# Attention worked by four heads: score pairs on row halves, biases on four row strips, values on column halves, heads written turned

## The diff under test

Attention goes by sixteen quads (mixer and query block, four heads). Heads lie in pairs, one on array rows 0 to 63 and one on rows 64 to 127, in place of one padded head each. For A, B and D four matmuls first lay the bias (B: the rotary part, 32 rows) into four banks, one on each strip of 32 rows; the scores of the heads are added on the row halves. C takes its distance bias from a mask per head, so it has no bias matmul. The forget gates are made on all 128 partitions, 32 for each head, and the loads that spread their rows go. Probabilities of up to four heads are turned into one bank. The values are stationary, 64 columns each, two heads in the two column halves, and the turned probabilities move: heads come out by features, pairs of heads on 128 partitions. The reciprocals of the sums are spread to that layout by four matmuls (broadcast stationary, identity moving) and copied by ScalarE, and VectorE multiplies them into the place from which the output projection reads. The turn of the whole block is gone; the output projection of a query block waits for that block alone. The first quad's scores are issued ahead of the last turns of the modulation rows. A band mask for four heads and four rows are loaded in each layer, in place of six row loads and eight of the gates.

```diff
@@ -91,6 +93,12 @@
     if g == "C":
         return (0, P) if i == 0 else ((i - 1) * P, 2 * P)
     return 0, P * (i + 1)
+
+
+def turn_jobs(g, i):
+
+    per = max(1, SEQ // keys(g, i)[1])
+    return [list(range(h, min(h + per, HEADS))) for h in range(0, HEADS, per)] if per < 4 else [list(range(HEADS))]
 
 
...
+    jobs += [(("S", u), "dve") for u in range(HEADS)]
     jobs += [(("mod", 1), "dve")]
-    n = len(UNITS)
-    jobs += [(("S", u), "dve") for u in range(3)]
-    for u in range(n):
-        jobs += [(("T", u), "act" if u % 2 else "dve")]
-        if u + 3 < n:
-            jobs += [(("S", u + 3), "dve")]
-    jobs += [(("mT", k), "act" if k % 2 else "dve") for k in range(KT)]
+    for q, quad in enumerate(QUADS):
+        if q + 1 < len(QUADS):
+            jobs += [(("S", u), "dve") for u in range(HEADS * (q + 1), HEADS * (q + 2))]
+        jobs += [(("T", q, j), "dve" if j % 2 else "act") for j in range(len(turn_jobs(*quad)))]
+        if q > 0:
+            jobs += [(("R", q - 1), "act")]
+    jobs += [(("R", len(QUADS) - 1), "act")]
...
+    rows = slopes[4:, None] * pos[None, :]
+    window = np.stack([window - 8 * slope * dist for slope in slopes[:4]], axis=1).reshape(P, 8 * P)
...
+    qA, kA = part(8, 2), part(10, 2)
+    qBn, qBr, kBr, kBn = part(12, 2), part(14), part(15), part(17, 2)
+    decay, softplus, positive, spare = part(16), part(17), part(18), part(19)
+    qC, kC, qD, kD = part(20, 2), part(22, 2), part(24, 2), part(26)
+    windowh, alibi = part(27, 2).rearrange("p a n -> p (a n)"), part(29)
...
+    rows_of = [tring[:, n, :] for n in range(4)] + [late[:, n * SEQ:(n + 1) * SEQ] for n in range(4)]
+    share_of = [qi[:, n, 0:2 * P] for n in range(2)]
+    turned_of = [pring[:, n, :] for n in range(3)] + [spare] + [late[:, n * SEQ:(n + 1) * SEQ] for n in range(4, 8)]
...
             def drain_pair(name, dst, m):
-                b = bank(name)
-                drain(name, (dst[0:64, 2 * m, :], b[0:64, :]), (dst[0:64, 2 * m + 1, :], b[64:128, :]))
+                drain(name, (dst[:, m, :], bank(name)[:, :]))
...
-                need(act, forget_landed, 8 * 16)
+                    drain_pair(("qBn", m), qBn, m)
...
+                def keep_turned(q, j):
+                    n = keys(*QUADS[q])[1] * len(turn_jobs(*QUADS[q])[j])
+                    drain(("T", q, j), (turned_of[q % 2 * 4 + j][:, 0:n], bank(("T", q, j))[:, 0:n]))
+
+                def keep_shares(q):
+                    wait_filled(act, ("R", q))
+                    if q >= 2:
+                        need(act, o_drained, q - 1)
+                    nc.scalar.activation(share_of[q % 2], bank(("R", q))[:, 0:2 * P], ACT.Copy).then_inc(act_drained, 1)
+
+                for u in range(HEADS):
                     exps(u)
-                for u in range(len(UNITS)):
-                    if u % 2:
-                        n = keys(*UNITS[u][:2])[1]
-                        drain(("T", u), (pring[:, u % 3, 0:n], bank(("T", u))[:, 0:n]))
-                    if u + 3 < len(UNITS):
-                        exps(u + 3)
-                for k in range(1, KT, 2):
-                    drain(("mT", k), (hT[:, k, :], bank(("mT", k))[:, :]))
+                need(act, qrope_ready, 1)
+                need(act, krope_ready, 2 + HEADS)
+                for q, quad in enumerate(QUADS):
+                    kept = list(range(0, len(turn_jobs(*quad)), 2))
+                    for h in range(HEADS):
+                        if q + 1 < len(QUADS):
+                            exps(HEADS * (q + 1) + h)
+                        if h in (0, 1) and h < len(kept):
+                            keep_turned(q, kept[h])
+                        if h == 1 and q > 0:
+                            keep_shares(q - 1)
+                keep_shares(len(QUADS) - 1)
...
+                nc.vector.tensor_tensor_scan(decay, softplus, positive, 0.0, ALU.add, ALU.add).then_inc(forget_ready, 1)
...
+                nc.vector.tensor_tensor(qBr, rope1, rope2, ALU.add).then_inc(qrope_ready, 1)
...
+                def keep_turned(q, j):
+                    n = keys(*QUADS[q])[1] * len(turn_jobs(*QUADS[q])[j])
+                    wait_filled(dve, ("T", q, j))
+                    nc.vector.tensor_copy(turned_of[q % 2 * 4 + j][:, 0:n], bank(("T", q, j))[:, 0:n]).then_inc(dve_drained, 1)
+
+                def keep_heads(q):
+                    g, i = QUADS[q]
+                    k = 2 * GROUPS.index(g)
+                    need(dve, o_filled, q + 1)
+                    wait_drained(dve, ("R", q))
+                    values, shares = [t.rearrange("p (m n) -> p m n", m=2) for t in (banks[6 + q % 2][:, 0:2 * P], share_of[q % 2])]
+                    nc.vector.tensor_tensor(hT[:, k:k + 2, i * P:(i + 1) * P], values, shares, ALU.mult).then_inc(o_drained, 1)
+
+                for u in range(HEADS):
+                    scores(u)
...
                 need(dve, nsink_ready, 1)
                 need(dve, topk_done, TT - 1)
-                for u in range(3):
-                    scores(u)
-                for u in range(len(UNITS)):
-                    if u % 2 == 0:
-                        n = keys(*UNITS[u][:2])[1]
-                        wait_filled(dve, ("T", u))
-                        nc.vector.tensor_copy(pring[:, u % 3, 0:n], bank(("T", u))[:, 0:n]).then_inc(dve_drained, 1)
-                    if u + 3 < len(UNITS):
-                        scores(u + 3)
-                    if u % HEADS == 0 and u > 0 or u == last_unit:
-                        for og in ([u // HEADS - 1] if u < last_unit else [u // HEADS]):
-                            g, i, _ = UNITS[og * HEADS]
-                            at = GROUPS.index(g) * HEADS * HD
-                            need(dve, o_filled, og + 1)
-                            link(nc.vector.reciprocal(rsd, sums[:, og * HEADS:(og + 1) * HEADS]))
-                            nc.vector.tensor_tensor(
-                                tok[:, i, at:at + 256].rearrange("p (h d) -> p h d", h=HEADS),
-                                banks[6 + og % 2][:, 0:256].rearrange("p (h d) -> p h d", h=HEADS),
-                                rsd.unsqueeze(2).to_broadcast([P, HEADS, HD]), ALU.mult).then_inc(o_drained, 1)
-                for k in range(0, KT, 2):
-                    wait_filled(dve, ("mT", k))
-                    nc.vector.tensor_copy(hT[:, k, :], bank(("mT", k))[:, :]).then_inc(dve_drained, 1)
+                need(dve, krope_ready, 2 + HEADS)
+                need(dve, rows_landed, 5 * 16)
+                for q, quad in enumerate(QUADS):
+                    if q + 1 < len(QUADS):
+                        for h in range(HEADS):
+                            scores(HEADS * (q + 1) + h)
+                    for j in range(1, len(turn_jobs(*quad)), 2):
+                        keep_turned(q, j)
+                    need(dve, probs_ready, HEADS * (q + 1))
+                    nc.vector.reciprocal(rsd[q % 2], sums[:, q * HEADS:(q + 1) * HEADS]).then_inc(shares_ready, 1)
+                    if q > 0:
+                        keep_heads(q - 1)
+                keep_heads(len(QUADS) - 1)
...
-                turn("afT", [(bank("afT")[0:4, i * P:(i + 1) * P], vA[:, i, 256:260], P) for i in range(TT)])
+                wait_bank(pe, "afT")
+                for i in range(TT):
+                    for h in range(HEADS):
+                        last = mm(bank("afT")[32 * h:32 * h + 32, i * P:(i + 1) * P],
+                                  vA[:, i, 256 + h:257 + h].to_broadcast([P, 32]), ident[:, :])
+                last.then_inc(psum_filled, 1)
...
-                turn_mods(1)
-
-
-                Q = {"A": qA, "B": qB, "C": qC, "D": qD}
-                K = {"A": lambda h: kA[:, h, :], "B": lambda h: kB[:, h, :], "C": lambda h: kC[:, h // 2, :],
-                     "D": lambda h: kD[:, :]}
+
+                Q = {"A": qA, "B": qBn, "C": qC, "D": qD}
+                K = {"A": lambda m: kA[:, m, :], "B": lambda m: kBn[:, m, :], "C": lambda m: kC[:, m, :], "D": lambda m: kD}
                 V = {"A": lambda h, t: vA[:, t, h * HD:(h + 1) * HD], "B": lambda h, t: vB[:, t, h * HD:(h + 1) * HD],
                      "C": lambda h, t: vC[:, t, (h // 2) * HD:(h // 2 + 1) * HD], "D": lambda h, t: vD[:, t, :]}
 
-                def unit_scores(u):
-                    g, i, h = UNITS[u]
+                def quad_scores(q):
+                    g, i = QUADS[q]
                     k0, n = keys(g, i)
-                    wait_bank(pe, ("S", u))
-                    mm(bank(("S", u))[:, 0:n], Q[g][:, h, i * P:(i + 1) * P], K[g](h)[:, k0:k0 + n])\
-                        .then_inc(psum_filled, 1)
-
-                def unit_turn(u):
-                    g, i, _ = UNITS[u]
-                    need(pe, probs_ready, u + 1)
-                    b = bank(("T", u))
-                    turn(("T", u), [(b[:, t * P:(t + 1) * P], tring[:, u % 4, t * P:(t + 1) * P], P)
-                                    for t in range(keys(g, i)[1] // P)])
-
```

(165 more changed lines are left out.)

84 lines of the change are left out of this document (25 added, 59 removed).

## The computation

```
# per mixer, 4 heads, queries in blocks of 128, causal
A: s = q k^T / 8 + cum[q] - cum[k]          # cum: running sum of log_sigmoid(a_f + b_forget), per head
B: s = [q_nope, rope(q_rot)] [k_nope, rope(k_rot)]^T / sqrt(96)   # 64 + 32 wide; k_rot shared by heads
C: s = q k^T / 8 - slope * (q_pos - k_pos)  # window of 128 keys, a sink logit per head, 2 kv heads
D: s = q k^T / 8 - slope * (q_pos - k_pos)  # only the 128 keys that an indexer picked, 1 kv head
out = softmax(s) v                          # C: the sink joins the sum only
merged = concatenate([out_a, out_b, out_c, out_d])     # 512 x 1024
x = x + gt1 * (merged @ w_out)
```

## Baseline

| | us |
|---|---|
| time, median of 3 runs | 1021.11 (1019.74 to 1021.45) |
| span of the profiled execution (its own time is not listed beside it) | 1016.7 |
| PE / DVE / ACT busy over the span | 964.8 / 581.5 / 313.0 |
| attention of the first layer, stretch from 190 to 278.4: PE / DVE / ACT busy | 85.42 / 60.60 / 56.48 of 88.4 |
| attention of the second layer, stretch from 680 to 768: PE / DVE / ACT busy | 85.02 / 59.78 / 56.37 of 88 |
| share of the chain that ended last: PE / DVE / DMA / ACT | 87% / 4% / 3% / 2% |

### One profiled run, no edit

One profiled execution on the slowest core, in us unless ns is written; L12 is line 12 of the kernel. 1 busy time (PEld: TensorE's weight loads), 2 busy tenths in 40 slices (PEclk: granted clock), 3 DMA queues, 4 the chain that ended last, 5 costly groups with the idle time before them and its releaser, 6 DMA issues.

```text
span 1016.7 us, 13182 instructions
## 1 busy us (share of the span) xinstructions
PE 964.8 (95%) x4883; PEld 597.9 (59%) x4883; DVE 581.5 (57%) x1333; ACT 313.0 (31%) x787; POOL 88.2 (9%) x84
## 2 busy tenths in 40 slices
PE   4899999999999899999999999999999979999996
PEld 1344465689744457676754445568884436667572
DVE  1359897867647652223295789796762255322327
ACT  3131324556512221112143122446662121111213
POOL 3001003100000010000240010300000001000012
PEclk9999999999999999999999999999999998999998
DMA  9987426710276789999686371151006138999936
GB/s 352 362 292 253 183 66 227 249 23 1 80 293 170 278 337 399 421 418 373 202 332 244 145 269 63 45 166 23 1 2 249 42 160 331 406 411 419 418 140 239
DMA packets 88551, 230.78 MB, mean 227 GB/s; under 512 B 37908, under 2 KB 52740, under 8 KB 73996
## 3 DMA queue, kind: packets, MB, share of 16 engines
q1 hardware_dynamic: 79560, 197.43, 52.1%
q0 software_dynamic: 5760, 20.97, 5.7%
q10 hardware_dynamic: 3168, 11.54, 2.8%
HBM read 212.04 MB, written 22.57 MB: 231 GB/s over the span
## 4 chain that ended last, share of the span: by engine, by line
PE 87%; DVE 4%; DMA 3%; ACT 2%; issue 2%; SPq 1%; POOL 1%; DVEq 0%; ACTq 0%; POOLq 0%
PE bank L1284 80%; PE bank L1301 5%; PE bank L1603 2%; DMA wbuf<-in_w_ada 2%; ACT shared L556 1%; DMA shared<-y_rows,ints 1%; SPq L1794 1%; DVE x L1237 0%; POOL shared L520 0%; DVE x L1246 0%; DVE tok L1010 0%; DMA y_rows<-tok 0%; ACT L646 0%; PE bank L1644 0%; DVE pring L1253 0%
## 5 line engine op out<-in xcount | busy, mean ns | idle before, releaser
L1284 PE MATMUL bank<-shared,wbuf 128*128 128x512 f32 (+2 forms) x640 | 240.3, 534 | 0.8 <-ACT shared L556 0.8
L1284 PE MATMUL bank<-shared 128*128 128x128 f32 (+4 forms) x1248 | 215.8, 329 | 1.8 <-DVE modT L816 1.8
L1284 PE MATMUL bank<-wbuf,shared 128*128 128x512 f32 (+3 forms) x672 | 198.9, 494 | 1.4 <-ACT shared L556 1.4
L1284 PEld LDWEIGHTS bank<-shared,wbuf 128*128 128x128 f32 (+1 forms) x640 | 110.3, 190 | 125.7 <-issue 119.7
L1284 PEld LDWEIGHTS bank<-shared 128*128 128x128 f32 (+1 forms) x1248 | 149.1, 188 | 28.5 <-issue 28.5
L1284 PEld LDWEIGHTS bank<-wbuf,shared 128*128 128x128 f32 (+1 forms) x672 | 99.3, 178 | 80.0 <-issue 74.3
L1284 PEld LDWEIGHTS bank<-shared,pring 128*128 128x128 f32 (+1 forms) x640 | 87.0, 187 | 29.2 <-issue 19.0
L1284 PE MATMUL bank<-shared,pring 128*128 128x64 f32 (+1 forms) x640 | 95.2, 290 | 0.0
L1176 DVE TENSOR_TENSOR tring<-bank,tring 128x256 f32<-128x256 f32 x22 | 9.3, 425 | 145.2 <-ACT tring L711 145.2
L556 ACT ACTIVATE shared<-bank 64x512 f32<-64x512 f32 (+3 forms) x86 | 48.8, 570 | 140.0 <-PE bank L1284 131.2
L646 ACT ACTIVATE tring<-tring,small 128x384 f32<-128x384 f32 (+5 forms) x128 | 69.2, 541 | 51.7 <-DVE small L946 50.3
(11 more groups left out here) (245 smaller groups left out, 949.2 us busy)
## 6 DMA issues: line engine op xcount, KB each, us to landing
wbuf<-in_w_ada SPq DMA_DIRECT2D x36, 1024.0 KB, 6.5
shared<-in_w_gate SPq DMA_DIRECT2D x20, 1024.0 KB, 14.6
shared<-in_w_up SPq DMA_DIRECT2D x20, 1024.0 KB, 18.0
shared<-in_w_down SPq DMA_DIRECT2D x20, 1024.0 KB, 17.1
shared<-in_w_ada SPq DMA_DIRECT2D x12, 1024.0 KB, 10.3
wbuf<-in_w_in SPq DMA_DIRECT2D x8, 1536.0 KB, 6.7
wbuf<-in_w_gate SPq DMA_DIRECT2D x12, 1024.0 KB, 6.5
wbuf<-in_w_up SPq DMA_DIRECT2D x12, 1024.0 KB, 8.6
```

What stands on the lines that cost most here:

```text
L1284: return nc.tensor.matmul(dst, lhsT, rhs, start=first, stop=last)
```

## Forecast, written ahead of the run

TensorE was taken to bound both attention stages, some 80 us a layer, hardly waiting. The terms summed to 13 us saved a layer, 26 in all, nearly all on the path: likeliest 995 us, between 978 and 1008.

## Timing with the edit

Run time went down by 1.6%.

The changed kernel takes 1004.64 us (median of 4 runs, 1003.24 to 1005.23) against 1021.28 us before: 16.6 us less, a ratio of 0.9837 (95% interval 0.9816 to 0.9858). The two profiled spans, one execution each, differ by 13.3 us. The forecast was 995 us, a gain of 26 us, in a range of 978 to 1008.

What follows compares the result with a forecast made beforehand.

Steps and rivals of the forecast that it cites:

- the pairing of values: Attention values: blocks in pairs at an estimated 0.27 us a pair, 20 us a layer against 31, about eleven saved.
- Scores and biases: Attention scores: pairs take 20 us a layer against 32, new biases of A, B and D about 8; four saved.
- the spread of the shares: Attention, each of 16 groups: spreading by two more pairs adds some 0.5 us, eight lost a layer.
- 1.5 at the start: Start of attention: first scores issued ahead of the modulation rows hide about 1.5 us of waits.
- 0.7 at the end: End of attention: a wait of 0.7 us goes with the 4.4 us of head turns; five saved together.
- half a microsecond for new waits: Attention by four heads: ScalarE nearly the limit at 128 keys, so one more microsecond was taken for waits.
- Turns were taken as unchanged: Attention turns of a layer: given as 16 us, with no change to their cost forecast.
- nearly all on the path: Both layers: nearly all of the 26 us saved on TensorE was to shorten the kernel's time.
- the removed turn of the whole block: Head turns at attention's end: 4.4 us and a wait of 0.7 go, five saved a layer.

## Looking back

### Why the prediction was right in direction and too large in size

**The main cause of the gain: value matmuls of two heads run at the same time on the two column halves.** The prediction gave the pairing of values eleven of its 13 us a layer. Thirty-two value instructions (sixteen head blocks) take 1.85 us, 0.23 us a pair of heads; before, one head's block took 0.21. Taken over a layer, 74 pairs at 0.24 us on average make 18 us where 148 blocks made 31: 13 saved. With the same matmuls ordered half by half, so that neighbours share a half, the kernel took 1020.3 us, against 1004.64 as changed and 1021 before (ratio to before 0.9987, 0.9971 to 1.0002): without that overlap the gain is gone. In detail, attention was then still some 3 us a layer shorter than before, and the wait for a load that is told below took most of it back. The Trainium skill, page "TensorEngine Tiling (Array Packing)", section "Key Properties", says that different tiles can load weights and multiply in parallel; the trace agrees where they alternate, with 1.85 us, and the order by halves shows 3.21 us where they do not.

**Scores and biases were sized right.** The prediction: pairs 20 us, biases 8, in place of 32. Two pairs of 512 columns take 1.91 us where four lone scores took 3.44, and four biases on row strips 1.08. Over all sizes that makes about 28 us: four saved, as forecast. The same holds for the spread of the shares (the reciprocals of the sums), 0.49 us in each of 16 groups, eight lost as forecast.

**The mis-sized terms within attention.** TensorE idled 3.0 us in each attention stage before. The prediction let 2.2 of that go (1.5 at the start, of which the row it names has 0.65 and the trace 0.91 more, and 0.7 at the end) and added half a microsecond for new waits; measured are 3.1 and 3.5 us, about two a layer more than it left. Four heads must be done before their turns may start: that costs 1.4 us a layer, 1.01 of it at the last group, which has no scores of a next one to fill the time. Another 1.1 and 1.7 us fall inside one group of turns, which needs a bank that VectorE has yet to empty; why VectorE is late there stays open, and in another execution of the same attention code the second layer's 1.7 us were absent. Turns were taken as unchanged, but cost about 18.6 us a layer in place of 16.4: a group of four takes 0.58 us, where four took 0.44. Two microseconds more than forecast from the values (13, not eleven) offset the turns, which is luck. So the attention stage, from the end of the projections before it to the output projection, is 9.8 and 10.0 us shorter, where some 13 were forecast. Forty turns that were put, in another run, between values and the output projection took 4.42 us, 0.11 each, with nothing added; so the added time is not in the turns as such. In attention they stand between matmuls on row halves and on column halves. The same page of the Trainium skill, "TensorEngine Tiling (Array Packing)", section "Key Properties", says that a change of tiling mode drains TensorE; the 0.14 us that a group gained would fit, but no run here changes that alone, so for the turns this is an argument only.

**The step that failed: "nearly all on the path".** The prediction counted the removed turn of the whole block, 4.4 us and its waits, as saved in both layers. In the first layer it lay beside a load. The last values release 6 MB of expert weights and, behind them on the same queue, the modulation block that VectorE sums in the middle of the output projection. The last values came only 3.9 us earlier, the projection 9.1; VectorE's wait grew from 7.5 to 12.1 us and held the drain of a projection tile. In both kernels the router parts of the first block of tokens start 14.2 us after that sum, so what TensorE does in between (2.1 us of idle time and a slow group of matmuls) decides nothing: only the 4.6 us by which the block came earlier are gained (294.49 to 289.91). The output projection took 59.2 us in place of 54.6. Two runs show it. With two modulation loads issued ahead of the experts the kernel took 999.94 us, 4.7 less. With 40 turns, whose results nobody uses, put in the place of the removed ones, 4.4 us of work, the first layer was no longer (111.37 us from its first scores to its router parts, 111.60 without the turns). With both edits the time was 1006.14 us; the turns then cost 2.8 us in the first layer, from the end of attention to the router parts, less than their length, since with the loads moved alone VectorE had still waited 4.3 us for a later modulation block. So this wait is the largest single term of the shortfall: moving two loads gives back 4.7 of the 9.4 us. By the two traces, whose spans differ by 13.3 us, 12.7 of the 26 us are missing: 4.6 in this projection, some 6 in attention's own terms (3 a layer), and 2 as the balance of smaller differences, which go both ways (the second layer's routing 1.7 us longer, the end of the first layer's experts 1.7 us shorter, 30.1 in place of 31.8). The kernel before was not run with the two loads moved; TensorE idled only 0.7 us there, so by estimate little would have come of it.

### What to carry to other kernels

Matmuls that use half of the array gain only if neighbours in the program sit on different halves: order them in turns, and count a pair at 1.1 to 1.3 lone ones by the traces here. Before a removed piece is counted as saved, ask what was loading beside it: a load that is released by the stage's end moves only as far as that end, not as far as the work behind it. Working in larger groups saves instructions, but each stage then waits for the slowest member of a group, most of all at the end (1.01 us here), where no next group's work fills the time.

### What the runs showed that was not expected

- After a wait of 2.11 us on TensorE the mean granted clock was 0.62 for the next 4.4 us, mostly the lower of its two levels (1.2 and 2.4 GHz), and 16 matmuls took 8.73 us in place of 7.03 to 7.13. With the values ordered by halves TensorE waited 2.14 us at the same place, the clock stayed at 1.00 and the 16 matmuls took 7.03 us; the router parts came 14.2 us after the modulation block in both, so the lower clock cost no time there. In the second layer's routing, after 3.80 us of idle time, the next 3.7 us ran at 0.50, 1.2 GHz throughout; at the same place before, after 3.76 us, the mean was 0.84. There the lower clock is about a microsecond of the 1.7 lost, and not a cost of the change's own work.
- With the value matmuls half by half, 10 us more work a layer lengthened the attention by only 7: waits for probabilities shrank by about 0.9 us as the work grew, and the wait inside a group of turns was absent, as it is in some executions without that order.
- The attention of one and the same code differed by 1.9 us between executions (74.95 and 76.87 us in the second layer), mostly by one wait of 1.69 us, inside a group of turns, for a bank that VectorE had yet to empty.
